# Sparse attention: score maps issued two at a time on the two row halves of TensorE

### Which function is being tuned?

```python
x = x + 0.5 * swiglu(rmsnorm(x, norm_ffn1), ...)
proj = rmsnorm(x, norm_mix) @ w_in                       # q, k, v of both kinds, gates
p = masked_softmax(q @ k.T * scale + bias_own, mask_own) # 8 dense heads
out_a = p @ v
p_slc = masked_softmax(q @ ks.T * scale + bias, d >= 0)  # 8 sparse heads, selected branch
p_win = masked_softmax(q @ kw.T * scale + bias, d >= 0)  # 8 sparse heads, window branch
out_b = g[0] * o_cmp + g[1] * (p_slc @ vs) + g[2] * (p_win @ vw)
x = x + concatenate([out_a, out_b]) @ w_out
x = x + 0.5 * swiglu(rmsnorm(x, norm_ffn2), ...)
x = second_block(rmsnorm(x, norm_final), ...)
```

### Which lines change?

The maps are renumbered so that each pair of neighbouring maps belongs to two heads on different row halves. The scores of both maps of a pair are issued together, the 128-column products of both first, then the 256-column products of both. In an even turn TensorE does the scores of a pair, half a weight unit and the transposes of the pair in front of it; in an odd turn half a weight unit and the outputs of that pair. ScalarE's copies and exponents stand in the odd turns, the copies ahead of the exponents; VectorE's bias and maximum stand in the even turns and its outputs in the odd ones. The buffers stay two of each. The first scores wait for both results of the compression stage (`hid_done` 2) instead of one.

```diff
+        def head_of(a):
+            if a >= 16:
+                return a - 16, 0
+            pair, r = divmod(a, 4)
+            which, odd = divmod(r, 2)
+            return 2 * pair + odd, which
...
             def scores(a):
                 if a >= 2:
-                    pe.wait_ge(sem("ttr_done"), 2 * (a - 1))
+                    pe.wait_ge(sem("ttr_done"), 2 * a)
                 else:
-                    pe.wait_ge(sem("hid_done"), a + 1)
+                    pe.wait_ge(sem("hid_done"), 2)
...
-                o, kbase, qbase, q, k, _, _ = MAPS(a)
-                b = bank[4 + a % 2]
-                pe.matmul(b[:, 0:P], av(qbase + q * S, [P], o, 64), av(kbase + k * S, [P], o, 64),
-                          start=True, stop=True)
-                pe.matmul(b[:, P:REV], av(qbase + q * S + P, [P], o, 64), av(kbase + k * S, [S], o, 64),
-                          start=True, stop=True).then_inc(sem("sc_full"), 1)
+                for m in range(M):
+                    for b in (a, a + 1):
+                        o, kbase, qbase, q, k, _, _ = MAPS(b)
+                        n = (P, S)[m]
+                        mm = pe.matmul(bank[4 + b % 2][:, m * P:m * P + n], av(qbase + q * S + m * P, [P], o, 64),
+                                       av(kbase + k * S, [n], o, 64), start=True, stop=True)
+                        if m:
+                            mm.then_inc(sem("sc_full"), 1)
...
             for s_ in range(24 + 2):          # TensorE
-                if s_ < 24:
+                if s_ < 24 and s_ % 2 == 0:
                     scores(s_)
...
-                if 1 <= s_ <= 24:
-                    probs_turn(s_ - 1)
...
                 if s_ >= 2:
-                    pv(s_ - 2)
+                    for a in (s_ - 2, s_ - 1) if s_ % 2 == 0 else (s_ - 3, s_ - 2):
+                        pv(a) if s_ % 2 else probs_turn(a)
...
-            for s_ in range(24 + 1):          # ScalarE
-                if s_ < 24:
-                    exp(s_)
-                if 1 <= s_:
-                    pt_copy(s_ - 1)
+            for s_ in range(24 + 2):
+                if s_ % 2:
+                    for a in (s_ - 3, s_ - 2):
+                        if a >= 0:
+                            pt_copy(a)
+                    for a in (s_ - 1, s_):
+                        if a < 24:
+                            exp(a)
...
             for s_ in range(24 + 2):          # VectorE
-                if s_ < 24:
-                    ttr(s_)
+                if s_ % 2 == 0:
+                    for a in (s_, s_ + 1):
+                        if a < 24:
+                            ttr(a)
                 beside(s_)
-                if 1 <= s_ <= 24:
-                    coef(s_ - 1)
+                if s_ % 2 == 0 and s_ >= 2:
+                    for a in (s_ - 2, s_ - 1):
+                        coef(a)
...
-                if s_ >= 2:
-                    o_out(s_ - 2)
+                if s_ % 2 and s_ >= 3:
+                    for a in (s_ - 3, s_ - 2):
+                        o_out(a)
```

More of the change, by code:

```diff
@@ L263, in dup @@
             return raw_ap(b, 512, c0, [[HD, n], [0, 2], [1, HD]])
+        def head_of(a):
[4 more added lines that the diff above has]
+            return 2 * pair + odd, which
         def MAPS(a):
             if a < 16:
-                h, which = divmod(a, 2)
+                h, which = head_of(a)
                 return (64 * (h % 2), KW if which else KS, QB, h // 2, h // 4,
@@ L2117, in cmp_add @@
                 dve.wait_ge(sem("oc_done"), 2)
-                dve.wait_ge(sem("o_done"), 9)
+                dve.wait_ge(sem("o_done"), 10)
                 for m in range(M):
-                    o = xg[:, m * D + 512:m * D + 832]
-                    dve.tensor_tensor(o, o, av(OC + 512 * m, [320]), ALU.add).then_inc(sem("oc_added"), 1)
+                    o = xg[:, m * D + 512:m * D + 896]
+                    dve.tensor_tensor(o, o, av(OC + 512 * m, [384]), ALU.add).then_inc(sem("oc_added"), 1)
             def ttr(a):
@@ L2129, in ttr @@
                     dve.wait_ge(sem("exp_done"), 2 * (a - 1))
-                h = 8 + a // 2 if a < 16 else a - 16
+                h = (8 if a < 16 else 0) + head_of(a)[0]
                 for m, (lo_, n) in enumerate(((0, P), (P, S))):
@@ L2154, in o_out @@
                 b = bank[6 + a % 2]
-                if a < 10 and a % 2 == 0:
+                h, which = head_of(a)
+                if a < 12 and which == 0:
                     dve.wait_ge(sem("cf_done"), a + 1)
-                    dve.tensor_tensor(raw_ap(xg, 2 * D, 512 + (a // 2) * HD, [[D, 2], [1, HD]]),
+                    dve.tensor_tensor(raw_ap(xg, 2 * D, 512 + h * HD, [[D, 2], [1, HD]]),
                                       b[:, REV:512].rearrange("p (m d) -> p m d", m=2),
@@ L2162, in o_out @@
                     dve.wait_ge(sem("cf_done"), a + 1)
-                    h = a // 2
-                    if a % 2:
+                    if which:
                         dve.wait_ge(sem("o_done"), a)
@@ L2169, in o_out @@
                         o = xg[:, m * D + 512 + h * HD:m * D + 512 + (h + 1) * HD]
-                        more = o if a % 2 else av(OC + 512 * m + h * HD, [HD])
+                        more = o if which else av(OC + 512 * m + h * HD, [HD])
                         last = dve.scalar_tensor_tensor(o, b[:, REV + m * HD:REV + (m + 1) * HD],
@@ L2175, in o_out @@
                     dve.wait_ge(sem("rc_done"), a + 1)
-                    h = a - 16
                     dve.tensor_tensor(raw_ap(xg, 2 * D, h * HD, [[D, 2], [1, HD]]),
@@ L2220, in beside @@
                     cmp_gated()
+                if s_ == 12:
                     cmp_add()
```

### Where does the old version spend its time?

How to read it: one execution, slowest core, us unless ns; L and a number is a source line. 1 busy time by engine, 2 the same in 40 slices (tenths; PEclk the granted TensorE clock), 3 DMA queues, 4 the chain that set the end, 5 groups by cost and what they waited for, 6 DMA issues and landing times.

```text
span 944.0 us, 14233 instructions
## 1 busy us (share of the span) xinstructions
PE 911.4 (97%) x4869; PEld 767.9 (81%) x4869; DVE 591.0 (63%) x880; ACT 493.4 (52%) x732; POOL 113.9 (12%) x107
## 2 busy tenths in 40 slices
PE   6999999999999999999999999999999999999996
PEld 5788888887787777888888877878788999999875
DVE  5655555558856445755555567889576766667664
ACT  6544444456755546444444447656656545445463
POOL 5120000020033402000000021632002000000020
PEclk9999999999999999999999999999999999999999
DMA  9696766448722224765556536352255665555511
GB/s 310 205 274 190 221 192 208 151 124 262 239 68 87 72 65 134 224 189 188 182 187 196 188 114 223 102 179 77 67 178 176 193 199 179 182 195 173 184 45 45
DMA packets 122040, 157.43 MB, mean 167 GB/s; under 512 B 10047, under 2 KB 83011, under 8 KB 122000
## 3 DMA queue, kind: packets, MB, share of 16 engines
q1 hardware_dynamic: 119648, 151.65, 50.1%
q0 software_dynamic: 1904, 4.65, 1.9%
q10 hardware_dynamic: 448, 0.59, 0.2%
HBM read 155.79 MB, written 1.07 MB: 166 GB/s over the span
## 4 chain that ended last, share of the span: by engine, by line
PE 84%; DVE 9%; ACT 4%; issue 2%; DMA 1%; SPq 0%; DVEq 0%; ACTq 0%
PE bank L468 21%; PE bank L470 21%; PE bank L469 21%; PE bank L498 4%; PE bank L500 4%; PE bank L499 4%; DVE w_lo L1721 2%; ACT w_hi L1203 1%; PE bank L580 1%; PE bank L681 1%; PE bank L851 1%; PE bank L849 1%; PE bank L859 1%; DMA w_raw<-in_w_ffn_up 1%; DVE arena L2336 1%
## 5 line engine op out<-in xcount | busy, mean ns | idle before, releaser
L1728 DVE TENSOR_TENSOR w_lo<-w_raw,w_hi 128x1024 fp32r<-128x1024 f32 x180 | 220.2, 1224 | 177.3 <-ACT w_hi L1212 177.3
L1212 ACT ACTIVATE w_hi<-w_raw 128x1024 fp32r<-128x1024 f32 x180 | 190.2, 1058 | 210.3 <-PE bank L470 173.6
L468 PE MATMUL bank<-w_hi,x_hi 128*128 128x512 f32 (+1 forms) x680 | 274.2, 403 | 8.5 <-DVE w_lo L1721 2.6
L470 PE MATMUL bank<-w_hi,x_lo 128*128 128x512 f32 (+1 forms) x680 | 265.6, 391 | 0.0
L469 PE MATMUL bank<-w_lo,x_hi 128*128 128x512 f32 (+1 forms) x680 | 265.4, 390 | 0.0
L468 PEld LDWEIGHTS bank<-w_hi,x_hi 128*128 128x128 f32 x680 | 128.6, 189 | 42.0 <-issue 9.9
L470 PEld LDWEIGHTS bank<-w_hi,x_lo 128*128 128x128 f32 x680 | 128.8, 189 | 27.6
L1721 DVE TENSOR_TENSOR w_lo<-w_raw,w_hi 128x1024 fp32r<-128x1024 f32 x97 | 121.2, 1276 | 47.0 <-ACT w_hi L1203 46.7
L469 PEld LDWEIGHTS bank<-w_lo,x_hi 128*128 128x128 f32 x680 | 129.1, 190 | 23.7
L1203 ACT ACTIVATE w_hi<-w_raw 128x1024 fp32r<-128x1024 f32 x108 | 111.8, 1055 | 41.5 <-PE bank L470 38.2
L468 PE MATMUL bank<-w_hi,h_hi 128*128 128x512 f32 (+1 forms) x312 | 120.2, 385 | 5.8 <-DVE h_lo L1870 2.5
(11 more groups left out here) (301 smaller groups left out, 914.1 us busy)
## 6 DMA issues: line engine op xcount, KB each, us to landing
w_raw<-in_w_ffn_gate SPq DMA_DIRECT2D x132, 256.0 KB, 2.9
w_raw<-in_w_ffn_up SPq DMA_DIRECT2D x132, 256.0 KB, 3.1
w_raw<-in_w_ffn_down SPq DMA_DIRECT2D x132, 256.0 KB, 2.9
w_raw<-in_w_in SPq DMA_DIRECT2D x104, 256.0 KB, 3.1
w_raw<-in_w_out SPq DMA_DIRECT2D x32, 256.0 KB, 3.4
w_raw<-in_w_ple_gate SPq DMA_DIRECT2D x16, 256.0 KB, 3.4
arena<-bias_rows POOLq DMA_DIRECT2D x8, 256.0 KB, 4.5
w_raw<-in_cmp_w_k SPq DMA_DIRECT2D x8, 256.0 KB, 4.5
```

The lines of the kernel that those rows point to most:

```text
L468: pe.matmul(out_, hi, wh, start=start, stop=False)
L470: return pe.matmul(out_, lo, wh, start=False, stop=stop)
L1212: act.activation(whi[:, slot * UNIT:(slot + 1) * UNIT], raw[:, slot * UNIT:(slot + 1) * UNIT], ACT.Copy).then_inc(sem("hi_done"), 1)
L1728: dve.tensor_tensor(wlo[:, s_], raw[:, s_], whi[:, s_].bitcast(F32), ALU.subtract).then_inc(sem("lo_done"), 1)
```

### How fast was the old version?

| | |
|---|---|
| device time, median of 3 runs | 945.37 us (945.11 to 948.29) |
| the profiled execution | 945.8 us, span 944.0 us, granted TensorE clock 0.994 |
| TensorE matmuls, busy | 911.4 us (97%) |
| VectorE, ScalarE, GpSimd, busy | 591.0 us (63%), 493.4 us (52%), 113.9 us (12%) |
| chain that ended last | TensorE 84%, VectorE 9%, ScalarE 4% |

### Faster or slower?

The kernel now needs 1.6% less time.

| | before | after |
|---|---|---|
| device time, median | 946.74 us (4 runs, 945.11 to 948.29) | 931.64 us (4 runs, 931.5 to 931.82) |
| ratio, 95% interval | | 0.9841 (0.9819 to 0.9863) |
| span of the profiled execution | 944.0 us | 930.0 us |
| TensorE matmuls, busy | 911.4 us | 897.2 us |

The change saves 15.1 us by the medians, 14.0 us by the two profiled spans. The runs of before spread over some 5 us from launch to launch (in a later comparison seven of them lay between 943.21 and 947.04, median 945.01), so a microsecond or two of the total may belong to the launch and not to the change. At a mean granted TensorE clock of 0.996, which all four runs of the changed kernel had, two of those seven took 943.21 and 943.76 us, some 12 us more than the changed kernel. The attention stage itself can be read more closely.

A forecast was written before the change was run, and what follows sets the result against it. The prediction took TensorE to bound the attention stage. Paired scores would save 0.70 us on each of 12 pairs, 8.4 us, with new and vanished waits cancelling, giving 937.0 us, range 933.5 to 942.5.

The forecast's parts named there:

- TensorE sets the pace there, so what it saves shows in the time: Attention stage, 320 to 330 us: TensorE busy all 10.00 us, so its savings show if the other engines keep up.
- the doubt: ScalarE's paired copies and exponents in the attention stage: some 3.6 us of a pair of about 6, so they should fit.
- Changing halves brings no drain: Compressed scores already alternate halves, 32 matmuls in 1.96 us, about 0.06 each, so changing row halves brings no visible drain.
- Products start in order, so a pass overlaps only its neighbour on the other half: Paired scores: matmuls issue in order, two passes per product, so a pair costs 1.10 us and saves 0.60.
- The term: Saving on the paired scores: 0.70 us a pair, taken between 0.60 and 0.85, times 12 pairs: 8.4 us.
- that count: Cost of a pair of scores with in-order passes of about 0.16 and 0.26 us: 0.16 + 0.16 + 3 x 0.26 = 1.10.
- The 64-row form is entered and left twice for two maps: Scores before the change: two maps enter and leave the 64-row form twice; no separate saving was given.
- New and old waits at the ends cancel: Both ends of the attention loop: small new waits cancel those that vanish; no size given.
- The way to a slower kernel: Paired transposes or outputs wait about 1 us per pair, halves do not overlap: 12 us added, some 3 saved, 954 us.

### Why the gain came, and why it was larger than predicted

The main cause is that float32 products on the two row halves of TensorE stream side by side. The scores of two maps took 2 x 0.85 us when each was issued alone and take 0.86 as a pair on different halves; 0.84 saved twelve times is 10.1 of the 12.1 us that the attention stage became shorter. With two thirds of the pairs put back on one half, in the same order of work, each such pair took 1.50 us and the kernel 937.87 us instead of 931.64; 5.15 us of that stand in the attention stage. With the paired scores alone, and the rest in its old order, the kernel took 933.89.

- *TensorE sets the pace there, so what it saves shows in the time: right.* It is busy for all of 10.00 us from 320 to 330 us after as before, and ScalarE, whose load was the doubt, waits for TensorE (10.3 us ahead of its copies in the stage).
- *Changing halves brings no drain: right.* The two first passes of a pair, one on each half, start within 0.05 us of each other, and a step into the 64-row form takes 0.32 us from a 128-row product whose step to its like takes 0.22. The Trainium skill's page "TensorEngine Tiling (Array Packing)", section "Key Properties", states that different tiles of the array can load weights and multiply in parallel, and that a change of the tiling mode, not of the tile alone, drains the engine. The trace agrees with both, though it does not show that the 0.10 us is such a drain.
- *Products start in order, so a pass overlaps only its neighbour on the other half; a pair saves 0.60 us that way, 0.85 if the halves run fully side by side, and 0.70 as the likely value: wrong.* The order is the step that failed. It was reasoned from the program's order and no row showed it. The overlap is full: 0.86 us for a pair, and 0.86 again with the products issued map by map, where strict order would have let only one pass of the first map overlap one of the second. The term measured 0.84 us a pair and not 0.70, so 10.1 us and not 8.4. The passes of 0.16 and 0.26 us in that count were halves of two steps; from start to start the four passes of one map took 0.21, 0.11, 0.22 and 0.31, by which strict order would still have given 1.07 us a pair.
- *The 64-row form is entered and left twice for two maps: seen, but put at nothing in the sum, without a reason.* Twelve turns have no scores any more. The step into the scores was 0.32 us instead of 0.22, which makes 12 x 0.10 = 1.2 us; where a weight unit stands in their place the step shrank by more (four transposes took 0.54 us to the scores before, 316.22 to 316.76, and 0.36 to a weight unit after, 317.74 to 318.10), which would make 12 x 0.18 = 2.2. An estimate of 1.2 to 2.2 us, then.
- *New and old waits at the ends cancel: right within 0.3 us.* Worked out from the steps on TensorE, the waits of before (0.8 us for the first transposes, 0.5 for the banks of the projections, 0.9 near the end) make 2.2 us. In their place stand 1.5 us ahead of the first scores, which now wait for both results of the compression, and 0.4 near the end.
- *The time, 937.0 us with a range from 933.5 to 942.5: too high.* The scores and the waits give 10.1 + 0.3 = 10.4 of the stage's 12.1 us. The 1.7 left lie within the estimate for the steps into and out of the scores. They are hardly the paired transposes and outputs: with the paired scores alone and those in their old order, the stretch from the first scores to the norm was 1.15 us longer, of which 0.93 were waits of TensorE. The stage's 12.1 us alone would have taken the kernel to 933.2 us from the median of 945.4 that the forecast started from. The other 1.9 us between the spans do not come from the new order of work: 1.2 arose in the first 30 us, where the programs do not differ, and 0.65 go with a stretch of 3.41 us at 1.2 GHz late in the kernel before, which the profiled execution of the changed kernel did not have and three near variants of it had.

The way to a slower kernel, in which paired transposes or outputs wait about 1 us for ScalarE in every pair while the halves do not overlap, did not come about. The paired transposes and outputs do not wait for ScalarE, and with the overlap there was no loss to make up.

### What carries over to other kernels?

Where a product uses 64 rows of the array, look for a second, independent one on the other 64 rows and issue them next to each other: for these float32 products of 128 and 256 columns, written to two PSUM banks, two cost what one does (0.86 against 0.85 us). What counts is which half each operand lies on, so a renumbering of the work can be the whole change; the order within the pair did not matter here. Read from the trace first that TensorE sets the pace of the stretch, and count the steps into and out of the 64-row form as well.

### What did the runs show of the hardware that was not expected?

- Two float32 products on different row halves start together (two passes within 308.2 to 308.25 us) and the pair ends as early as one alone: 0.86 against 0.85 us.
- In the profile's records the later product of one half overtakes an earlier one of the other half: with the four products issued map by map, all four 128-column passes had started by 308.50 us and no 256-column pass had.
- On one half the passes follow one another, and the scores of a second map there add 0.64 us (1.50 against 0.86), less than the 0.85 of one map's scores issued by themselves. The other 0.2 us lie at the ends: in such a pair the first 128-column pass took 0.21 us to the next start and the others 0.11, the last 256-column pass 0.31 and the others 0.22.
- Shortly after an idle time of TensorE of 2.54 us its granted clock fell from 2.4 to 1.2 GHz for 3.41 us in the kernel before; after the same idle time the changed kernel kept 2.4 GHz. The kernels with this fall took 583.3 to 583.4 us behind the attention stage, the one without it 582.75.
